# VectorE applies the MLP's relu and ScalarE squares; the last slot and the w_up and w_down loads in another order

## The diff under test

Relu moves from ScalarE to VectorE and the square from VectorE to ScalarE, for all pairs of hidden blocks. In the last slot ScalarE casts four pieces of w_up (blocks 2 and 3) that GpSimd cast, TensorE may use the eighth PSUM bank, and `wo(6, 1)` stands ahead of the second chunk's readout; `hT_T(9)`, `row_sums(9)`, `scale_rows(9)`, `gate(7)` and others move. ScalarE copies the sample rows' product qC out of PSUM, which VectorE read. The first pieces of w_down each wait only for what lies under their own quarter, one piece goes ahead of the fourth, and two x1 stores go behind w_up loads. In the MLP `post` of a tile's second half and the sample state's updates move behind the next tile's second relu.

```diff
 UP7 = 16
+
+DOWN = ((0, 0), (0, 1), (0, 2), (1, 0), (0, 3)) + tuple((cb, q) for cb in range(1, 4) for q in range(4) if (cb, q) != (1, 0))
...
     stage_of.update({n: x % 2 for x, n in enumerate(late)})
-    last = [("upp", blk, half) for blk in range(8) for half in range(2)] + [("dnp", cb, q) for cb in range(4) for q in range(4)]
+    last = [("upp", blk, half) for blk in range(8) for half in range(2)] + [("dnp", *cq) for cq in DOWN]
...
 
-    def down_free(e):
-
-        for ev in (("o_n",), ("o_C",), ("o_pool",), ("o_ps1", 3), ("s_x1",), ("full", "hT", 9, 1), ("st_x1", 7, 0), ("st_x1", 7, 1), ("f", 0, UP7 - 2)):
+    def down_free(e, q):
+
+        events = ((("o_n",), ("o_pool",), ("o_ps1", 3), ("s_x1",), ("full", "ro", 7, 1)), (("full", "ro", 7, 1), ("htok", 7, 1), ("full", "hh", 7, 1)),
+                  (("o_C",), ("full", "hh", 7, 1), ("f", 0, UP7 - 2)), (("full", "hT", 9, 1), ("st_x1", 7, 0), ("st_x1", 7, 1)))
+        for ev in events[q]:
             e.wait_ge(*at(*ev))
...
     tail = lambda i: ("qk", 0, 3) if i == 0 else ("u", i, 1)
@@ -607,13 +611,13 @@
         e.wait_ge(*at("upc", 0, 0)); e.wait_ge(*at("upc", 0, 1))
         up(0, 0, T)
         wo(6, 0)
+        clock["banks"] = 8
         readout(7, 0)
         up(0, 2, T)
+        wo(6, 1)
+        readout(7, 1)
         e.wait_ge(*at("upc", 1, 0)); e.wait_ge(*at("upc", 1, 1))
         up(0, 4, T)
-        readout(7, 1)
-        wo(6, 1)
-        hT_T(9)
         hh(7, 0)
         up(0, 6, T)
         hh(7, 1)
@@ -623,15 +627,15 @@
         up(0, 10, T)
         s_mix()
         wo(7, 0)
-        s_wo()
         e.wait_ge(*at("upc", 3, 0)); e.wait_ge(*at("upc", 3, 1))
         up(0, 12, T)
+        hT_T(9)
+        s_wo()
+        wo(7, 1)
         s_sum(1)
-        wo(7, 1)
         up(0, 14, T)
 
 
-        clock["banks"] = 8
         for kk in range(2):
...
 
-        relu_n = {"n": 0, "key": None, "before": None}
-
-        def relu(t, m, n):
-            r = (rlE if t == 0 and m < UP7 else rl)[:, relu_n["n"] % 2, :]
-            if relu_n["before"]:
-                e.wait_ge(*at("f", *relu_n["before"]))
-            relu_n["before"], relu_n["key"] = relu_n["key"], (t, m)
-            relu_n["n"] += 1
-            w = n if n > T else 2 * T
-            evac(("up", t, m), r[:, 0:w], bank("up", t, m)[:, 0:w], AF.Relu)
+        rn = {"n": 0}
+
+        def square(t, m, n):
+            r = (rlE if t == 0 and m < UP7 else rl)[:, rn["n"] % 2, :]
+            rn["n"] += 1
+            e.wait_ge(*at("read", "up", t, m))
+            dst = fT[t if t < 2 else 0]
+            if n > T:
+                e.activation(out=dst[:, m, :], in_=r[:, 0:T], func=AF.Square).then_inc(*sig("act", "fs_", t, m))
+                e.activation(out=fTs[:, m, :], in_=r[:, T:n], func=AF.Square).then_inc(*sig("act", "f", t, m))
+                G.found[("fs", m)] = G.found[("f", t, m)]
+            else:
+                e.activation(out=dst[:, m:m + 2, :], in_=r.rearrange("p (a n) -> p a n", a=2), func=AF.Square).then_inc(*sig("act", "f", t, m))
...
-            if i < 6:
-                gate(i + 1)
+            gate(i + 1)
+            if i == 6:
+                evac(("qC",), sT[0][:, :], bank("qC")[:, 0:128])
...
 
-
-        row_sums(9)
-        relu(0, 0, T)
-        gate(7)
+        def cast_up(blk, half):
+            up_free(e, blk)
+            e.wait_ge(*at("upp", blk, half))
+            e.activation(out=wup[blk][:, 4 * half:4 * half + 4, :], in_=staged(("upp", blk, half), 4), func=AF.Copy).then_inc(*sig("act", "upc", blk, half))
+
+
+        evac(("pt",), pto[0:15, :], bank("pt")[0:15, :])
+        cast_up(2, 0)
+        for ev in (("pooled", 7), ("qa", 7, 1), ("aL", 7, 1)):
+            e.wait_ge(*at(*ev))
+        square(0, 0, T)
+        cast_up(2, 1)
         out_sums("wo", 6, 0)
         head_squares(7, 0)
         state_copy(7, 0)
-        relu(0, 2, T)
         head_scale(7, 0)
-        relu(0, 4, T)
+        square(0, 2, T)
         head_squares(7, 1)
+        out_sums("wo", 6, 1)
         state_copy(7, 1)
+        square(0, 4, T)
         head_scale(7, 1)
-        out_sums("wo", 6, 1)
         hh_evac(7, 0)
-        hT_half(9, 0)
-        relu(0, 6, T)
+        cast_up(3, 0)
+        square(0, 6, T)
         hh_evac(7, 1)
-        evac(("nT",), kws[0:4, :], bank("nT")[0:4, 0:128])
-        relu(0, 8, T)
+        cast_up(3, 1)
         e.wait_ge(*at("s_den"))
         small(("s_hln",), sc[:, 15:16], sc[:, 14:15], AF.Ln, scale=1.0 / 128)
         e.activation(out=sc[:, 16:17], in_=sc[:, 15:16], func=AF.Exp, scale=-0.5).then_inc(*sig("act", "s_hrs"))
-        relu(0, 10, T)
+        square(0, 8, T)
+        row_sums(9)
+        evac(("nT",), kws[0:4, :], bank("nT")[0:4, 0:128])
+        square(0, 10, T)
         evac(("s_mT",), mixTs[:, :, :].rearrange("p k m -> p (k m)"), bank16("s_mT")[:, 0:256])
         out_sums("wo", 7, 0)
+        square(0, 12, T)
+        hT_half(9, 0)
         e.wait_ge(*at("full", "s_wo"))
         s_squares(1, bank("s_wo")[:, 0:256])
         s_root(1)
-        relu(0, 12, T)
         out_sums("wo", 7, 1)
-        relu(0, 14, T)
+        square(0, 14, T)
         e.wait_ge(*at("s_x1"))
         s_squares(2, xs[:, :])
 
+        for ev in (("o_m",), ("o_pool",), ("o_ms", 3), ("o_ns", 3)):
+            e.wait_ge(*at(*ev))
 
         for blk in range(8):
             for t in range(2):
                 for m in (4 * blk, 4 * blk + 2):
                     if t or m >= UP7:
-                        relu(t, m, T)
+                        square(t, m, T)
...
         out_sums("dn", 1, 0); out_sums("dn", 1, 1)
         for t in range(2, 8):
-            for kk in range(2):
-                e.wait_ge(*at("full", "hT", 8 + t, kk))
             for m in range(32) if t == TS else range(0, 32, 2):
-                relu(t, m, T + 32 if t == TS else T)
+                if m == 0:
+                    e.wait_ge(*at("full", "dn", t - 1, 1))
+                square(t, m, T + 32 if t == TS else T)
...
 
         def s_readout():
-            e.wait_ge(*at("full", "qC"))
-            chain(e.tensor_scalar(out=sT[0][:, :], in0=zs[:, 2, :], scalar1=sc[:, 10:11], scalar2=None, op0=ALU.mult), "s_c", 10)
-            chain(e.scalar_tensor_tensor(out=sT[0][:, :], in0=bank("qC")[:, 0:128], scalar=sc[:, 6:7], in1=sT[0][:, :], op0=ALU.mult, op1=ALU.add), "read", "qC")
+            e.wait_ge(*at("read", "qC"))
+            chain(e.tensor_scalar(out=sT[1][:, :], in0=zs[:, 2, :], scalar1=sc[:, 10:11], scalar2=None, op0=ALU.mult), "s_c", 10)
+            chain(e.scalar_tensor_tensor(out=sT[0][:, :], in0=sT[0][:, :], scalar=sc[:, 6:7], in1=sT[1][:, :], op0=ALU.mult, op1=ALU.add), "s_c", 13)
...
 
-        rn = {"n": 0}
-
-        def square(t, m, n):
-            r = (rlE if t == 0 and m < UP7 else rl)[:, rn["n"] % 2, :]
-            rn["n"] += 1
-            e.wait_ge(*at("read", "up", t, m))
-            dst = fT[t if t < 2 else 0]
-            if n > T:
-                e.tensor_tensor(out=dst[:, m, :], in0=r[:, 0:T], in1=r[:, 0:T], op=ALU.mult).then_inc(*sig("dve", "fs_", t, m))
-                e.tensor_tensor(out=fTs[:, m, :], in0=r[:, T:n], in1=r[:, T:n], op=ALU.mult).then_inc(*sig("dve", "f", t, m))
-                G.found[("fs", m)] = G.found[("f", t, m)]
-            else:
-                e.tensor_tensor(out=dst[:, m:m + 2, :], in0=r.rearrange("p (a n) -> p a n", a=2), in1=r.rearrange("p (a n) -> p a n", a=2),
-                                op=ALU.mult).then_inc(*sig("dve", "f", t, m))
+        relu_n = {"n": 0, "key": None, "before": None}
+
+        def relu(t, m, n):
+
+            r = (rlE if t == 0 and m < UP7 else rl)[:, relu_n["n"] % 2, :]
+            if relu_n["before"]:
+                e.wait_ge(*at("f", *relu_n["before"]))
+            relu_n["before"], relu_n["key"] = relu_n["key"], (t, m)
+            relu_n["n"] += 1
+            w = n if n > T else 2 * T
+            e.wait_ge(*at("full", "up", t, m))
+            e.tensor_scalar(out=r[:, 0:w], in0=bank("up", t, m)[:, 0:w], scalar1=0.0, scalar2=None, op0=ALU.max).then_inc(*sig("dve", "read", "up", t, m))
...
 
         masked(7, 0); masked(7, 1)
-        e.wait_ge(*at("full", "pt"))
-        e.tensor_copy(out=pto[0:15, :], in_=bank("pt")[0:15, :]).then_inc(*sig("dve", "read", "pt"))
         e.tensor_scalar(out=mfin[:, :], in0=gz[32:36, T - 1:T], scalar1=-1.0, scalar2=None, op0=ALU.mult).then_inc(*sig("dve", "mfin"))
         post("wo", 5, 1)
         pooled(7)
-        for ev in (("pooled", 7), ("qa", 7, 1), ("wts", 7, 1), ("aL", 7, 1)):
-            e.wait_ge(*at(*ev))
-        square(0, 0, T)
-        scale_rows(9, 0); scale_rows(9, 1)
+        relu(0, 0, T)
+        state(7, 0)
         post("wo", 6, 0)
-        state(7, 0)
         head_sums(7, 0)
         head_rows(7, 0)
-        square(0, 2, T); square(0, 4, T)
+        relu(0, 2, T)
         state(7, 1)
         head_sums(7, 1)
+        post("wo", 6, 1)
+        relu(0, 4, T)
         head_rows(7, 1)
-        post("wo", 6, 1)
```

(90 more changed lines are left out.)

## What the kernel has to compute

```python
hn = (_rmsnorm(x, g_pre1) * (1.0 + sc1) + sh1)        # sh, sc, ga: adaLN, silu(c) @ w_ada + b_ada
z = hn @ w_in                                          # q, k, v, o (4 heads x 128), gates, u (512)
h = mLSTM(q, k, v, gates)                              # chunkwise, state C, n, m carried on
h = _rmsnorm(h, g_head) * sigmoid(o)
p_out = pooled(u, windows 2, 4, 8, 16) @ w_pool * pool_scale
mix = concat([h, p_out]) @ w_out
x = x + ga1 * _rmsnorm(mix, g_post1)
hn2 = _rmsnorm(x, g_pre2) * (1.0 + sc2) + sh2
f = square(relu(hn2 @ w_up))                           # 4096 wide
f = f @ w_down
x = x + ga2 * _rmsnorm(f, g_post2)
```

## Where the time went without the edit

| what | before |
|---|---|
| median of 3 runs | 891.91 us |
| the profiled execution's own time | 894.25 us |
| its span (slowest core, of 873.1 to 892.4) | 892.4 us |
| busy TensorE / VectorE / ScalarE / GpSimd | 770.1 / 399.6 / 359.5 / 238.6 us |
| share of TensorE in the chain that ended last | 68% |
| DMA moved | 142.79 MB, mean 160 GB/s |

### One profiled run, no edit

The page is one execution under the profiler, slowest core; times in us unless marked ns, Lnnn a source line. Parts: engine busy times, 40 slices in busy tenths (PEclk is TensorE's granted clock), DMA queues, the critical chain, the costliest instruction groups (busy, mean ns, idle before and its releaser), DMA issues.

```text
span 892.4 us, 17805 instructions; the slowest of 8 cores (873.1 to 892.4 us)
## 1 busy us (share of the span) xinstructions
PE 770.1 (86%) x6169; PEld 533.6 (60%) x6212; DVE 399.6 (45%) x723; ACT 359.5 (40%) x775; POOL 238.6 (27%) x206
## 2 busy tenths in 40 slices
PE   0564867988989998947999999999999999999995
PEld 0242544556465674734788887658577485684862
DVE  0051373455628447494862036224353362643611
ACT  2143555666656666733431144223323233141311
POOL 3100454153343534662655431011110110201101
PEclk9977997999999999978999999999999999999998
DMA  7998866448978668984699815002023041120201
GB/s 216 267 305 239 217 225 210 152 184 120 183 238 269 213 201 257 342 294 172 203 279 291 290 73 190 1 24 74 2 104 86 24 132 36 60 84 24 72 1 48
DMA packets 83477, 142.79 MB, mean 160 GB/s; under 512 B 7002, under 2 KB 50718, under 8 KB 82350
## 3 DMA queue, kind: packets, MB, share of 16 engines
q1 hardware_dynamic: 83390, 141.65, 52.0%
HBM read 120.17 MB, written 21.92 MB: 159 GB/s over the span
## 4 chain that ended last, share of the span: by engine, by line
PE 68%; DMA 10%; DVE 7%; issue 4%; SPq 4%; ACT 4%; POOL 1%; DVEq 0%; ACTq 0%; POOLq 0%
PE ps L587 23%; PE ps L687 18%; PE ps L305 8%; PE ps L659 6%; DMA stg<-w_ada 3%; DMA stg<-w_in 3%; PE ps L311 3%; PE ps L368 2%; PE ps L286 1%; SPq L1644 1%; DMA x1scr<-xq 1%; DMA xn<-x_p 1%; PE ps L380 1%; DVE mixT L1211 1%; DVE hn L1105 1%
## 5 line engine op out<-in xcount | busy, mean ns | idle before, releaser
L687 PE MATMUL ps<-wdn,fT 128*128 128x512 bf16 x750 | 165.6, 379 | 1.1 <-issue 0.2
L706 ACT ACTIVATE rl<-ps 128x512 f32<-128x512 f32 (+1 forms) x136 | 75.1, 553 | 133.1 <-PE ps L587 97.0
L687 PEld LDWEIGHTS ps<-wdn,fT 128*128 128x128 bf16 x768 | 75.1, 98 | 89.3 <-issue 0.2
L1478 POOL TENSOR_TENSOR stg<-stg,ftmp 128x1024 f32<-128x1024 f32 x15 | 35.7, 2383 | 332.6 <-DVE ftmp L1120 332.6
L587 PE MATMUL ps<-hT,wup 128*128 128x256 bf16 (+1 forms) x1024 | 117.6, 276 | 3.9 <-ACT rlE L706 1.6
L1342 DVE TENSOR_TENSOR fT<-rl 128x512 bf16<-128x512 f32 x104 | 86.1, 845 | 65.8 <-ACT rl L706 65.8
L587 PE MATMUL ps<-hTb,wup 128*128 128x256 bf16 x1024 | 113.5, 273 | 0.1
L587 PEld LDWEIGHTS ps<-hT,wup 128*128 128x128 bf16 x1024 | 99.7, 98 | 20.7 <-issue 4.9
L587 PEld LDWEIGHTS ps<-hTb,wup 128*128 128x128 bf16 x1024 | 100.0, 98 | 12.6 <-issue 0.2
L1120 DVE SCALAR_TENSOR_TENSOR ftmp<-ps,stat,GA 128x1024 f32<-128x1024 f32 x31 | 39.8, 1282 | 148.2 <-ACT stat L753 148.1
L305 PE MATMUL ps<-hT,w_in_t 128*128 128x256 bf16 x768 | 93.5, 284 | 12.1 <-ACT w_in_t L716 11.5
(11 more groups left out here) (248 smaller groups left out, 932.7 us busy)
## 6 DMA issues: line engine op xcount, KB each, us to landing
stg<-w_ada SPq DMA_DIRECT2D x24, 1024.0 KB, 10.3
stg<-w_up SPq DMA_DIRECT2D x16, 1024.0 KB, 8.5
stg<-w_down SPq DMA_DIRECT2D x16, 1024.0 KB, 8.8
stg<-w_in SPq DMA_DIRECT2D x10, 1024.0 KB, 15.2
xn<-x_p SPq DMA_DIRECT2D x16, 512.0 KB, 7.5
mub<-muscr SPq DMA_DIRECT2D x16, 512.0 KB, 5.9
xq<-x_p SPq DMA_DIRECT2D x16, 512.0 KB, 8.1
x1scr<-xq SPq DMA_DIRECT2D x16, 512.0 KB, 5.9
```

The source lines that it names most:

```text
L687: ins = e.matmul(pv[:, half * 512:(half + 1) * 512], lhsT=fT[0][:, k, j * 128:(j + 1) * 128], rhs=wdn[:, k, half * 512:(half + 1) * 512], ...
L706: e.activation(out=out, in_=src, func=func, **kws_).then_inc(*sig("act", "read", *group))
L1478: e.tensor_tensor(out=x, in0=x, in1=ftmp[:, j, :], op=ALU.add).then_inc(*sig("pool", "res", tag, i, j))
```

## A guess before measuring

TensorE has no gap from about 442 us, so only its starved last slot can pay: pooling 4.5, less 1.5 for casts, projection 5, sample chain 2, together 10 of 15.55 us; forecast 882 us, 874 to 889.

## Measured

About level: a run takes 0.44% more time than it did.

The changed kernel takes 894.17 us (median of 14 runs, 890.36 to 898.81) where the kernel before takes 891.05 us (14 runs, 888.01 to 892.31). The ratio is 1.0044, with a 95% interval of 1.0029 to 1.0058: slower by 3 us, which is little and yet clear of the noise.

A forecast was written before the change was run, and what follows sets the result against it.

The forecast's parts named there:

- The MLP: After the last slot: relu and square per pair stay far below TensorE's 1.75 us, so no gain and no loss.
- the last slot: Where TensorE starves, from 380 to 420 us: 10 us gained of 15.55 us of holes.
- pooling: VectorE's four pooling operations in the last slot fall from 8.6 to about 4 us: 4.5 us gained.
- casts: ScalarE's casts, about 1.9 us each, stand ahead of the head's squares in the last slot: some 1.5 us given back.
- the projection: Second output projection ahead of the blocked readout in the last slot: 3.4 us of work fills part of the wait, 5 us gained.
- the sample chain: In the last slot, fewer slowed steps and no wait on the chain ahead of the sample rows' transpose: 2 us gained.
- Reading PSUM keeps VectorE clear of GpSimd: Last slot: VectorE reads PSUM instead of SBUF pairs, whose squares had taken 7.72 us for four; no separate gain given.
- the head chain 3 us earlier: Last slot, ahead of the readout: pooling's 4.5 us gain, less some 1.5 us for ScalarE's casts ahead of the head's squares.
- an eighth bank: Last slot: TensorE gets an eighth PSUM bank along with the earlier second projection; no separate gain given.
- w_down was to come earlier: DMA-bound in 442 to 475 us; its stream starts earlier, as the last w_up pieces no longer wait on a store; no size.
- The prediction's strongest case against itself: ScalarE's casts and squares delay head chain, w_down no earlier, TensorE waits before the down product, small tile stalls: 897 us; slower 0.05.

## Review

### Why the prediction was wrong

The forecast was 882 us (874 to 889); the time is 894.17 us. Two steps failed, with about the same weight. The MLP, which was to neither gain nor lose, lost 7.2 us in its last four tiles; and the last slot, which was to gain 10 us, gained 3.3. The first of them is what made the kernel slower than before.

**The main cause.** The prediction said that relu and square per pair stay far below TensorE's 1.75 us, so that the MLP neither gains nor loses. That is true of the busy time (a relu on VectorE takes 0.69 us, a square on ScalarE 0.63) and false of the order. Relu is what frees the PSUM bank of the up product. The change moved it into VectorE's list, where in tiles 4 to 7 the post of the tile before and two updates of the sample state, 7.0 us together, stand between relu 2 and relu 4. TensorE has six pairs of work, 10.5 us, for the four banks of the up product and the two that relus 0 and 2 have freed. Then it waited 1.6 to 1.9 us in each of these tiles, 6.7 us in all on every core, where it waited not once before. Tiles of 57.4 us became 59.1 to 59.4, and the four tiles lost 7.2 us. With the two updates moved apart, behind relus 8 and 14, and nothing else changed, the waits were gone, the four tiles took 7.3 us less, and the kernel took 886.32 us, 7.9 us less and 0.55% below the kernel before (ratio 0.9945). Two controls: the same place for post and updates in the kernel before, whose relus are ScalarE's, left the tiles at 57.33 us (ratio 0.9982); and the changed kernel with post and updates put back to where the kernel before had them, which now means ahead of the first relu, was slower still (904.43 us, ratio 1.0159). It takes both, relu on VectorE and the block ahead of a relu.

**What tipped it.** A shorter block would have been borne. The post releases a residual add on GpSimd (2.35 us), and the first update, whose inputs both lie in SBUF, ran beside it and took 2.53 us in place of 0.68. With the updates ahead of the post, in the same place, the block shrank to 5.2 us, TensorE did not wait, and the time was 887.57 us. The Trainium skill, SBUF — State Buffer, section "Who interferes with whom", states that a VectorE instruction with two SBUF inputs contends with a GpSimd instruction that reads SBUF. By that rule, the trace agrees: the add ran from 658.37 to 660.72 us, and the update that started beside it, at 658.74, ended at 661.27, some 0.6 us behind the add.

**The last slot.** The prediction gave it 10 us; it gained 3.3 on the mean of the cores. By stretches: up to the second chunk's readout 1.1 us were lost, where the prediction's terms for pooling and casts gave 3; from there to the sample rows' transpose 8.8 were gained, against 7 for the projection and the sample chain; from there to the first up product of tile 1, 4.8 were lost, for which it had no term; the rest up to the down product gained 0.4. Point by point:

- Pooling was to fall from 8.6 to about 4 us. It fell to 3.5 us (378.76 to 382.24), and for the reason given: the one slow operation, of 2.47 us, ran beside GpSimd's residual add. But the 8.6 (8.5 by its rows, 379.59 to 388.13) stood for the slowest core; over the eight cores of that trace pooling had taken 3.0 to 8.6 us, 7.0 on the mean, so the mean gain was 3.5 us.
- Reading PSUM keeps VectorE clear of GpSimd: right. VectorE's 32 relus up to 475 us took 0.67 to 0.69 us on every core whatever GpSimd did, where its squares from SBUF had taken up to 2.5 us.
- The projection was to fill part of the wait for the second readout, with the head chain 3 us earlier. The projection filled it, but the readout came 20.6 us after the slot's first up product, where it had come at 19.6. The first readout now waited for the first relu, and so for the pooling (9.0 us after the first up, before 5.9). And the second waited until VectorE's head rows had freed the banks of the first (5.3 us), which stood behind ScalarE's new cast of 1.89 us and a sum of squares. With these two moved behind the head's squares, and the updates apart, the readout came 1.9 us earlier on the mean, and so did the down product, though by less than its scatter from core to core; the time was 884.26 us, not clear of the 886.32 without this edit. GpSimd also still slowed the first chunk's head chain: behind the post that starts a residual add, a 128x4 operation of VectorE with two inputs in SBUF took 2.06 us on every core, where the second chunk's took 0.15. The prediction counted on an eighth bank and did not ask who holds the three that a readout takes.
- The sample chain was to give 2 us. It did more than that: the wait of 3.50 us for it fell to 0.38 us, and at its transpose the slot was 7.7 us ahead (33.7 us after the first up product, before 41.4).
- From there to tile 1's first up product 13.7 us became 18.5, of which 0.9 are the transposes that the change put there. The rest was not foreseen: the sums of squares for tile 1's rows now stood behind ScalarE's casts and the square of hidden blocks 8 and 9, the scaling of these rows took VectorE 3.05 us on the slowest core, after 1.41, and TensorE waited 1.7 to 3.5 us for them on seven of the eight cores. On the eighth the scaling took 1.41 us and there was no such wait. With this work moved into idle time ahead of it, and the updates apart, the stretch took 13.1 us on every core, where with the updates apart alone it took 19.1 on the mean. Of these 6 us the down product kept 3.0 on the mean, as for the most part a later wait for the sample rows took the place (0.8 to 3.1 us on each core); the time was 884.02 us (ratio 0.9917), again not clear of the 886.32.
- w_down was to come earlier: right. On the mean of the cores its first cast started 72.2 us after the slot's first up product, before 74.9, and TensorE waits for it in neither trace.

**The other side.** The prediction's strongest case against itself named small stalls at each tile, with 897 us, and put them down to ScalarE's delays. The stalls came, but from VectorE's list. It did not ask, for each instruction that had moved, what stands ahead of it there; through tiles 4 to 7 the chain of the kernel before has TensorE alone in it, and so showed nothing of this.

**Left open.** Where the 1.3 us gained between the first down product and tile 3 come from was not tried by itself; the kernel before has a wait of 1.20 us for a relu in the up product of tile 2, which the changed kernel has not. What the slot's steps are worth one by one is shown for the stretches named, and not for the whole time.

### What to carry to other kernels

When an operation that frees a buffer moves to another engine, compare the longest block ahead of it in the new list with the producer's buffered work, not the busy time per item: here 7.0 us of block against 10.5 us of banks, with 4.2 us gone before the block began. Put long side work between releases, one piece at a time; and order it so that what starts GpSimd comes after VectorE's operations with two SBUF inputs. A gain at the end of a stage is real only when each wait behind it has been checked too.

### What the runs showed of the hardware

A short wait of TensorE can cost more than itself. Behind the 32 waits of 1.58 to 1.94 us in tiles 4 to 7 of the changed kernel (eight cores, four tiles) the granted clock stayed at 1.00, the 2.4 GHz level. With the post and the updates ahead of the first relu the waits were 2.6 to 2.9 us, and behind 29 of 32 the clock fell to 0.50, the 1.2 GHz level, for a time: 0.50 for 2 us and 0.65 on the mean of the 2 us after that in the tile read. Of tiles 4 to 6, those with such a fall took 61.5 to 62.1 us, one with a longer fall 63.3. Behind the other three waits, of 2.92, 2.61 and 2.92 us, the clock stayed up, and the tiles took 60.4, 60.1 and 60.4 us. So the fall cost about 1.5 us, and the length of the wait alone does not tell whether it comes. The Trainium skill, TensorE: Matmul & The Clock Gate, section "What's actually happening", states the same two levels, the lower one behind idleness. By that rule, the trace agrees for 29 of the longer waits.

An operation of VectorE with two inputs in SBUF can take several times as long while GpSimd works: 2.53 us in place of 0.68 (128x512) and 2.06 in place of 0.15 (128x4) beside a residual add. A 128x512 product with one input in PSUM took 0.68 us with the add beginning during it, and relus that read PSUM 0.67 to 0.69 us throughout.
